# Routing tokens from unnormalised rows in a two-layer mixer and expert network

**Trace summary.** One profiled execution on the slowest core, in us unless ns is written; L12 is line 12 of the kernel. 1 busy time (PEld: TensorE's weight loads), 2 busy tenths in 40 slices (PEclk: granted clock), 3 DMA queues, 4 the chain that ended last, 5 costly groups with the idle time before them and its releaser, 6 DMA issues.

```text
span 902.2 us, 24821 instructions
## 1 busy us (share of the span) xinstructions
PE 761.2 (84%) x11021; PEld 572.5 (63%) x11021; DVE 290.4 (32%) x823; ACT 202.8 (22%) x366; POOL 1.5 (0%) x10
## 2 busy tenths in 40 slices
PE   3799999999597998667997999989668898789674
PEld 2486665676375766545775788858456687667553
DVE  0303121712631221101224399861552122112112
ACT  2214211422331112011222312340531121211100
POOL 0000000000000000000000000000000000000000
PEclk9899989999799999879999999999879999999978
DMA  9999757417969999999999685442219996999996
GB/s 354 379 394 336 265 212 274 158 37 311 398 247 419 421 419 420 420 421 417 421 385 364 208 294 186 187 173 108 93 48 420 421 417 283 369 416 424 416 422 243
DMA packets 70666, 284.18 MB, mean 315 GB/s; under 512 B 3520, under 2 KB 11840, under 8 KB 62016
## 3 DMA queue, kind: packets, MB, share of 16 engines
q1 hardware_dynamic: 70592, 283.05, 79.7%
HBM read 281.99 MB, written 1.05 MB: 314 GB/s over the span
## 4 chain that ended last, share of the span: by engine, by line
PE 65%; DMA 16%; DVE 8%; issue 4%; SPq 3%; ACT 2%; DVEq 0%; ACTq 0%
PE ps L829 15%; DMA ring<-w_down 8%; PE ps L845 8%; DMA ring<-w_gate 7%; PE ps L701 6%; PE ps L628 6%; PE ps L810 5%; PE ps L541 4%; PE ps L435 4%; PE ps L478 3%; SPq L402 3%; PE ps L838 2%; DMA ring<-ada_w 2%; DVE work L1261 2%; PE ps L682 1%
## 5 line engine op out<-in xcount | busy, mean ns | idle before, releaser
L829 PE MATMUL ps<-ring,work 128*32 128x128 f32 x4992 | 162.1, 286 | 43.5 <-DMA ring<-w_gate 18.0
L829 PEld LDWEIGHTS ps<-ring,work 128*32 128x32 f32 x4992 | 148.5, 115 | 58.7 <-issue 39.2
L1043 ACT ACTIVATE work<-ps 128x128 f32<-128x128 f32 x47 | 13.1, 278 | 364.2 <-PE ps L829 364.2
L1448 DVE TENSOR_TENSOR work<-ps,work 128x128 f32<-128x128 f32 x47 | 13.7, 291 | 224.9 <-PE ps L829 224.9
L810 PE MATMUL ps<-work 32*128 32x256 f32 x816 | 63.6, 418 | 9.6 <-issue 7.0
L1261 DVE SCALAR_TENSOR_TENSOR work<-work,vecs 128x256 f32<-128x256 f32 x176 | 70.0, 475 | 0.0
L845 PE MATMUL ps<-ring,work 128*32 128x256 f32 x992 | 62.9, 390 | 4.9 <-DMA ring<-w_down 3.9
L701 PE MATMUL ps<-hT,ring 128*128 128x256 f32 x256 | 58.0, 389 | 3.9 <-ACT hT L889 3.9
L1043 ACT ACT_TABLE_LOAD x47 | 60.3, 1283 | 1.2 <-issue 0.3
L701 PEld LDWEIGHTS ps<-hT,ring 128*128 128x128 f32 x256 | 49.3, 195 | 13.9 <-issue 6.8
L810 PEld LDWEIGHTS ps<-work 32*128 32x128 f32 x816 | 39.7, 193 | 26.3 <-issue 22.9
(11 more groups left out here) (251 smaller groups left out, 825.8 us busy)
## 6 DMA issues: line engine op xcount, KB each, us to landing
ring<-w_gate SPq DMA_DIRECT2D x32, 2048.0 KB, 24.2
ring<-ada_w SPq DMA_DIRECT2D x24, 2048.0 KB, 11.6
ring<-w_up SPq DMA_DIRECT2D x22, 2048.0 KB, 25.0
ring<-w_down SPq DMA_DIRECT2D x22, 2048.0 KB, 25.6
expert_slots<-w_up SPq DMA_DIRECT2D x10, 2048.0 KB, 28.2
expert_slots<-w_down SPq DMA_DIRECT2D x10, 2048.0 KB, 28.9
ring<-pw SPq DMA_DIRECT2D x8, 1024.0 KB, 13.9
ring<-w_uq SPq DMA_DIRECT2D x3, 1536.0 KB, 8.0
```

Source lines behind the costliest of these rows:

```text
L829: ins = mm(PS[BLK * q:BLK * q + BLK, i, 0:P], hgb[:, k, :], w[:, k, q * P:(q + 1) * P], start=(k == 0), stop=(k == KD - 1))
L1043: A(sg, PS[:, 0, 0:P], ACT.Silu).then_inc(silu_done[l], 1)
```

**Old kernel.**

| | before |
|---|---|
| time, median of 3 | 907.38 us (907.37 to 908.11) |
| profiled execution, own time | 904.27 us |
| its span, first to last instruction | 902.2 us |
| mean granted TensorE clock | 0.942 |
| TensorE matmul busy | 761.2 us (84%) |
| VectorE busy | 290.4 us (32%) |
| ScalarE busy | 202.8 us (22%) |
| chain that ended last, by engine | PE 65%, DMA 16%, DVE 8% |
| read from HBM | 281.99 MB |

**Computes.**

```python
for i in range(DEPTH):
    shift1, scale1, gate1, shift2, scale2, gate2 = jnp.split(mod_all[i][:, None, :], 6, axis=-1)
    h = rms_norm(x, norm1_g[i]) * (1 + scale1) + shift1
    y = mla_mixer(...) if i % 2 == 0 else conformer_conv_mixer(...)
    x = x + gate1 * y
    h = rms_norm(x, norm2_g[i]) * (1 + scale2) + shift2
    gates = route(h, router_w, router_bias)
    x = x + gate2 * moe_ffn(h, gates, w_gate[i], w_up[i], w_down[i])

def route(h, router_w, router_bias):
    scores = jax.nn.sigmoid(h @ router_w)
    biased = scores + router_bias
    # group of 4 experts with the largest sum of its two best; then the best 2 in it
    ...
    w = jnp.take_along_axis(scores, expert_idx, axis=-1)
    w = w / jnp.sum(w, axis=-1, keepdims=True)
    # gates: w at the picked experts, else 0

def moe_ffn(h, gates, w_gate, w_up, w_down):
    for e in range(N_EXPERTS):
        a = jax.nn.silu(h @ w_gate[e]) * (h @ w_up[e])
        out = out + gates[..., e:e + 1] * (a @ w_down[e])
    return out
```

**Modification.** The second norm of each layer is no longer made in `hT`. The router's weights are multiplied by the norm's gain, the logits come from `XT` as it is, and are scaled per token by the reciprocal root mean square, computed by ScalarE on the transposed rows; the shift's part of the logits is a matmul of its own. Transposes and logits of the first six feature blocks are issued inside the last quarter of the mixer's output projection. Gain, scale and shift are applied when the gathered rows are evicted from PSUM. Numbering the slots uses a scan over the picks, the gather's first half starts with the first half of the permutation, and the slot weights are made after the rows of the first block have been copied. Modulation products move: 12 and 13 into attention, 22 and 23 into the second route, 14 to 16 behind the logits.

```diff
-ADA_GROUPS = ((0, 4), (4, 12), (12, 18), (18, 24))
+ADA_GROUPS = ((0, 4), (4, 12), (12, 18), (18, 22), (22, 24))
...
-    first += [("uq", 0)] + ada(8) + [("uq", 1)] + ada(9) + [("uq", 2)] + ada(10, 11) + [("wo", 0)] + ada(12)
-    first += [("wo", 1)] + ada(13, 14, 15, 16, 17)
+    first += [("uq", 0)] + ada(8) + [("uq", 1)] + ada(9) + [("uq", 2)] + ada(10, 11, 12, 13)
+    first += [("wo", 0), ("wo", 1)] + ada(14, 15, 16, 17)
     second = [("pw1", 0)] + ada(18) + [("pw1", 1)] + ada(19) + [("pw1", 2)] + ada(20) + [("pw1", 3)]
-    second += ada(21, 22, 23) + [("pw2", 0), ("pw2", 1)]
+    second += ada(21) + [("pw2", 0), ("pw2", 1)] + ada(22, 23)
...
+            def token_rows(l, k):
+
+                pe.wait_ge(resid, 2 * KD * l + k + 1)
+                at = (k if k < 4 else k % 2) * P
+                for t in range(NT):
+                    ins = tr(tok_piece(t, max(k // 2 - 1, 0))[:, at:at + P], XT[:, k, t * P:(t + 1) * P], ident)
+                if k in (3, 5, 7):
+                    ins.then_inc(tok_done, 1)
+
+            def logits(k):
+
+                for t in range(NT):
+                    ins = mm(PS[:, 1, t * E:(t + 1) * E], XT[:, k, t * P:(t + 1) * P], rwg[:, k, :], start=False,
+                             stop=(k == KD - 1 and t == 1))
+                if k == KD - 1:
+                    ins.then_inc(logits_done, 1)
+
+            def shift_logits(l):
+
+                pe.wait_ge(rw_ready, l + 1)
+                for k in range(KD):
+                    mm(PS[:, 1, 2 * E:3 * E], mods[:, l, 24 + k:25 + k].to_broadcast([P, P]),
+                       V[:, VC["router_w"] + k * E:VC["router_w"] + (k + 1) * E], start=(k == 0), stop=False)
+                mm(PS[:, 1, 384:512], turn8[:], spread.rearrange("p j k q -> p (j k q)"), start=False, stop=False)
+
             def project(mx, i, x, ready):
                 u, half = (("wo", "pw2")[mx], i // 2), i % 2
                 w = unit_ap(u)
                 if half == 0:
                     wait_unit(pe, u)
+                if i == 3:
+                    for k in range(4):
+                        token_rows(mx, k)
+                    shift_logits(mx)
+                    for k in range(4):
+                        logits(k)
                 for m in range(2):
+                    if i == 3 and m == 1:
+                        for k in (4, 5):
+                            token_rows(mx, k)
+                            logits(k)
...
+                    if h in (5, 7):
+                        ada(12 + h // 7)
...
             def route(l):
-                n = 2 * l + 1
-                if l == 0:
-                    ada(13)
-                norm_sums(n)
-                if l == 0:
-                    ada(14)
-                    ada(15)
-                    ada(16)
-                for k in range(KD):
-                    pe.wait_ge(h_ready, 8 * n + k + 1)
-                    c = BLK * (k % 4)
-                    ins = mm(PS[c:c + BLK, 0, 0:T], V[:, VC["router_w"] + k * E:VC["router_w"] + k * E + BLK],
-                             hT[:, k, :], start=(k < 4), stop=(k >= 4))
-                ins.then_inc(logit_sums, 1)
-                for i in range(4):
-                    t, half = divmod(i, 2)
-                    for j in range(4):
-                        ins = tr(PS[:, HTOK_BANKS[i], j * P:(j + 1) * P],
-                                 hT[:, half * 4 + j, t * P:(t + 1) * P], ident)
-                    ins.then_inc(htok_done, 1)
-                    if i == 0:
-                        pe.wait_ge(logit_rows, l + 1)
-                        for t_ in range(NT):
-                            ins = mm(PS[:, 1, t_ * E:(t_ + 1) * E], small[:, LOGITS + t_ * P:LOGITS + (t_ + 1) * P],
-                                     sel[:, 0:E], start=True, stop=True)
-                        ins.then_inc(logits_done, 1)
-                if l == 0:
-                    ada(17)
+                for k in (6, 7):
+                    token_rows(l, k)
+                    logits(k)
+                for a in ((14, 15, 16), (22,))[l]:
+                    ada(a)
                 pe.wait_ge(picks_ready, l + 1)
                 picks = [small[:, 256 + t * E:256 + (t + 1) * E] for t in range(NT)]
                 b = PS[:, 1, :]
+                pos = b[:, 4 * E:6 * E].rearrange("p (t e) -> p t e", e=E)
                 for t in range(NT):
-                    ins = mm(b[0:E, 64:64 + P], picks[t], ones, start=(t == 0), stop=(t == NT - 1))
-                mm(b[:, 0:E], con_("before"), picks[0], start=True, stop=True)
-                mm(b[:, E:2 * E], con_("before"), picks[1], start=True, stop=False)
-                mm(b[:, E:2 * E], ones, picks[0], start=False, stop=True).then_inc(counts_done, 1)
-                pe.wait_ge(count_copied, l + 1)
-                c16, nblk = small[0:E, 512:512 + P], small[0:E, 640:641]
-                b = PS[:, 2, :]
-                mm(b[:, 0:E], c16, con_("tri16", E, 0, E), start=True, stop=True)
+                    mm(b[0:E, 128:129], picks[t], ones[:, 0:1], start=(t == 0), stop=(t == NT - 1))
+                mm(pos[:, 0, :], con_("before"), picks[0], start=True, stop=False)
+                mm(pos[:, 1, :], con_("before"), picks[1], start=False, stop=False)
+                mm(pos[:, 1, :], ones, picks[0], start=False, stop=False)
+                pe.wait_ge(prefix_ready, l + 1)
+                for t in range(NT):
+                    for s_ in range(NT):
+                        ins = mm(pos[:, t, :], ones, prefix(s_)[:, 0:E], start=False, stop=(t == s_ == NT - 1))
+                ins.then_inc(pos_done, 1)
+                ada((17, 23)[l])
                 pe.wait_ge(blocks_ready, l + 1)
-                mm(b[0:E, 64:65], con_("tri16", E, 0, E), c16[:, 0:1], start=True, stop=True)
-                mm(b[0:E, 65:66], con_("tri16", E, 0, E), nblk, start=True, stop=True).then_inc(offs_done, 1)
-
-                pe.wait_ge(htokl_ready, 4 * l + 4)
+                count, nblk = small[0:E, 645:646], small[0:E, 640:641]
+                mm(b[0:E, 129:130], con_("tri16", E, 0, E), count, start=True, stop=True)
+                mm(b[0:E, 130:131], con_("tri16", E, 0, E), nblk, start=True, stop=True).then_inc(offs_done, 1)
+
+                def gather(k, t, low):
+                    x = (htokl if low else htokh)[:, t, :].rearrange("p (q k) -> p k q", k=KD)[:, k]
+                    return mm(PS[:, GATHER_BANKS[k], :], x, perm[:, t, :], start=(t == 0 and not low),
+                              stop=(t == 1 and low))
+
+                pe.wait_ge(htokl_ready, 6 * l + 6)
+                pe.wait_ge(perm_ready, NT * l + 1)
+                for k in range(6):
+                    gather(k, 0, False)
+                    gather(k, 0, True)
+                pe.wait_ge(perm_ready, NT * l + 2)
                 for k in range(KD):
-                    if k == 0:
-                        pe.wait_ge(perm_ready, 2 * l + NT)
-                    if k >= 4:
-                        pe.wait_ge(gather_stored, 8 * l + k - 3)
-                    if k == 4:
+                    if k == 5:
                         pe.wait_ge(slots_ready, l + 1)
                         tb = small[0:E, 1024:1024 + NTAB]
-                        mm(PS[0:1, 3, 0:NTAB], ones[0:E, 0:1], tb, start=True, stop=True)
-                        mm(PS[:, 3, P:P + MAXB], ones[0:E, :], small[0:E, 1152:1152 + MAXB], start=True,
+                        mm(b[0:1, 256:256 + NTAB], ones[0:E, 0:1], tb, start=True, stop=True)
+                        mm(b[:, 320:320 + MAXB], ones[0:E, :], small[0:E, 1152:1152 + MAXB], start=True,
                            stop=True).then_inc(rows_done, 1)
-                    c = slice(k * P, (k + 1) * P)
-                    for t in range(NT):
-                        mm(PS[:, GATHER_BANKS[k % 4], :], htokh[:, t, c], perm[:, t, :], start=(t == 0), stop=False)
-                        ins = mm(PS[:, GATHER_BANKS[k % 4], :], htokl[:, t, c], perm[:, t, :], start=False,
-                                 stop=(t == NT - 1))
+                    if k >= 6:
+                        pe.wait_ge(gather_stored, KD * l + k - 5)
+                    for t in range(0 if k >= 6 else 1, NT):
+                        gather(k, t, False)
+                        ins = gather(k, t, True)
                     ins.then_inc(gather_done, 1)
-                if l == 0:
-                    ada_turn(2)
+                    if k == 6:
+                        ada_turn((2, 4)[l])
...
-                norm(2 * l + 1)
-                act_e.wait_ge(logit_sums, l + 1)
-                A(small[:, LOGITS:LOGITS + T], PS[:, 0, 0:T], ACT.Copy).then_inc(logit_rows, 1)
-                act_e.wait_ge(logits_done, l + 1)
-                A(small[:, 0:2 * E], PS[:, 1, 0:2 * E], ACT.Sigmoid).then_inc(scores_ready, 1)
-                for i in range(4):
-                    t, half = divmod(i, 2)
-                    act_e.wait_ge(htok_done, 4 * l + i + 1)
```

(211 more changed lines are left out.)

147 lines of the change are left out of this document (79 added, 68 removed).

**Forecast.** The prediction took the weight stream to carry both expert stages, behind a chain alternating between TensorE, ScalarE and VectorE. Its terms, 8.5 + 4.5 + 2 less about 2.5, gave 12.5 us won: 895.0 us, range 888 to 902.

**Outcome.** The kernel now needs 0.61% less time.

| | before | changed |
|---|---|---|
| time, median | 907.38 us | 902.0 us (900.65 to 903.17, 4 runs) |
| ratio to before, 95% interval | | 0.9939 (0.9922 to 0.9957) |
| profiled execution, own time | 904.27 us | 903.17 us |
| its span | 902.2 us | 901.3 us |

The change won 5.5 us (0.0061 of 907.38, interval 3.9 to 7.1), 12.5 had been forecast. Differences of a microsecond or two between single traces can be chance; where several kernels share the code of a stage, all of them are given.

What follows compares the result with a forecast made beforehand.

Steps and rivals of the forecast that it cites:

- What bounds the kernel: Both expert stages: carried by the weight stream, so an earlier restart should reach the end nearly in full.
- the late slot weights counted as free: After the gather's last eviction: waiting for it gives nothing for the stream's restart, but lets the first block start sooner.
- the gains ahead of it: Before the restart, first layer 8.5 us: scores about 5, picks and count about 1.5, low halves about 2.
- the 2.5 set aside: Attention and gathers: about 2.5 us lost to modulation products moved into attention and gathers at the lower clock.
- The first block sooner: Start of the expert stage: some 4 us sooner than 673.85; half counted in the second layer, none in the first.
- The scores: Route up to the scores: net about 5 us won in the first route, 1 us in the second.
- The insertion: Inside the last projection: 33 small TensorE operations added, at about 0.195 us each, about 6.5 us.

Runs made afterwards that it cites:

- the kernel before with the blocks' new signal alone: Kernel before, with each expert block's slot weights signalled apart from the rows and TensorE waiting on their own semaphore: ratio 1.0008 (0.9984 to 1.0032).

**Why the gain was less than half of what was forecast.**

The direction held and the size did not: 5.5 us came, 12.5 had been forecast, from 907.38 to 902.0 us (ratio 0.9939, interval 0.9922 to 0.9957). The main cause has two parts. The slot weights, put behind the gather's last eviction, kept the weight stream waiting, and made ahead of VectorE's wait for the table rows they gave 3.7 us back (ratio 0.9898, 0.9876 to 0.9919). The modulation products moved out of the second mixer let TensorE's clock fall, and idle products in their places gave 2.5 us back (ratio 0.9911, 0.9887 to 0.9936; this interval overlaps a little with the changed kernel's, while the stage itself shows 2.9 us). With the slot weights early and the real products back in their places the kernel took 10.9 us less than before (ratio 0.9880, 0.9853 to 0.9908), so 5.4 of the missing 7.0 us.

- **What bounds the kernel.** The forecast said that both expert stages are carried by the stream, so that an earlier restart reaches the end nearly in full. Its evidence was two entries of 35.0 and 33.8 us for a down projection on the chain of waits. They are the time from the issue of a transfer to its landing; TensorE itself never stood longer than 1.2 us for a down projection in the kernel before. In the first layer the step held: with the slot weights early the restart moved from 253.2 to 247.5 us and the first residual after the experts from 485.6 to 480.6, and the DMA share was 1.01 from 260 to 430 us in every trace. In the second it failed: the end came 227.7 to 228.4 us after the first block in the kernel before, the changed one and the one with the slot weights early, whether the stream had restarted 2.7 us after that block or 1.9 us before it. There the queue, some 70 us into the stage, waited 22.5 to 26.3 us for TensorE to free a slot, and went on 94 to 98 us after the first block; the rest, 134 to 135 us, was the same in all eight traces. A stream that restarts sooner comes to this stop sooner and gains nothing behind it. The row of DMA shares of the kernel before has this stop as a 6 among nines, in the slice from 744 to 767 us, while the first stage has nines alone behind its start. The late restart did cost something even there: in the four traces with the slot weights late TensorE waited 0.7 to 1.8 us for transfers between 700 and 760 us, in the other four not at all.

- **The step that failed first: the late slot weights counted as free.** The forecast said that their new place "gives nothing" for the restart and counted only the gains ahead of it, 8.5 us in the first layer. The gains ahead were near: the second half of the permutation was ready 6.5 us earlier (238.0 against 244.5 us), where 8.5 less the 2.5 set aside had been forecast. But the distance from there to the restart grew from 11.4 to 15.2 us, as it now holds 10.6 us up to the gather's last product, an eviction of 0.78 us, the copy of the rows and 3.4 us of weights in a row. 2.7 us were left of the 6.5. Part of this growth is the clock of that one trace: in two others with the same code in this stage the distance was 13.6 us and the restart came at 249.4 and 249.6 us, against 255.9 and 257.4 in two traces of the code before. With the weights early it was 10.5 us in both kernels that have them so; the late weights thus cost 3.1 to 4.7 us of restart. In the second layer the distance grew from 11.0 to 13.6 us, and was 9.0 and 9.2 with the weights early. VectorE had stood idle for 4.9 us while the first layer's gather ran, waiting for the table rows; there the weights cost nothing.

- **The first block sooner.** The forecast had it some 4 us sooner in each layer, worth nothing in the first and half in the second. It started 7.4 us earlier in the first layer, and as forecast that gave nothing. In the second, where the time follows it, it started only 0.3 us earlier, so the 2 us counted for it did not come.

- **The scores.** The forecast was 5 us won in the first route and 1 in the second. It gave no price to the passes over `hT` and the router product that went away; for its 5 and 1 they would have to be worth 7.6 and 8.9 us. Measured from the last projection's start to the scores: 45.1 us before and 40.0 after in the first, so 5.1, as forecast (38.3 in two traces with the same code at a clock of 1.00). In the second, 42.3 before and 43.7 after: 1.4 lost. There the projection with its inserted transposes and logits took 39.1 us against 29.1, where the same insertion cost 7.4 us in the first layer (35.4, against 28.0 without the modulation product that stood in it). The insertion had been forecast at 6.5, and at a clock of 1.00 that holds: it cost 5.7 us in the first layer (33.8 us in those two traces) and 6.0 in the second (35.1 us with the real products back). The rest, 1.7 and 4.0 us, came in traces with a lower clock in the projection, 0.85 and 0.93 in the first layer, 0.62 to 1.00 in the second. The idle products brought back only 0.7 of the 4.0.

- **The term that was missing: the clock in the second mixer.** No part of the sum spoke of this stretch. The change takes two modulation products out and moves the third. Behind a wait for VectorE, between 590 and 600 us, the granted clock was 0.75 and 0.56 where it had been 1.00. A group of layer-norm products there took 3.78 us against 1.99, the modulation product behind it 3.06 against 1.92, and from the first projection's end to the second's start it took 39.3 us against 36.4. Eight idle products in each of two of the old places brought 36.4 back, with the clock at 1.00 and the stream untouched, and won as much as the real products put back (ratio 0.9910, 0.9884 to 0.9935). This agrees with the Trainium skill, "TensorE: Matmul & The Clock Gate", section "What's actually happening", by which a gate sets the array's clock according to how busy the engine has been of late. The forecast did set 2.5 us aside for the attention's products and gathers at a lower clock; with the products in attention the last projection began 2.8 us later, in four other traces 1.5 to 2.6, in the slowest one 6.1.

- **What stays open.** In the changed kernel and its five variants the first expert stage took 232.4 to 234.9 us from the restart to the first residual, against 229.9 and 230.0 in the kernel before and in the kernel before with the blocks' new signal alone. In the changed kernel's trace that took all that was left of the earlier restart: the first residual came at 485.6 us against 485.8. About 1 us is a gap in TensorE's issue late in the stage, 2.3 to 2.9 us long against 1.3 and 1.4, for which the profile names no wait, and in some of the traces the clock falls behind it. The late gap of the changed kernel in the chain of waits:

```profile
447.72 2.34 issue
450.06 0.41 PE ps L862 x5
```

  The blocks' new signal alone did not lengthen the stage (230.0 us). What does was not found. A rule of the Trainium skill bears on it, "Runtime: NRT & Kernel Launch", section "Instruction fetch mechanics": a taken branch to a target outside the two pages held must wait for a fetch. No run here shows whether this gap is such a fetch.

**What to carry to other kernels.**

Before a late producer is moved behind other work, list everything that waits for it, the weight stream's reuse of its memory too, and look for idle time of its engine ahead of that work. An earlier restart of the stream and an earlier first block are worth different amounts in each stage: look whether the DMA share stays full through the whole stage or has a hole in which the queue waits for a slot, and not only at the transfers on the chain at its end. A transfer on the chain is shown from issue to landing, which is not how long the engine waited. Small products between two long waits of TensorE may be paying for their place by keeping the clock up; before moving them, read the granted clock in the stretch that they leave.

**What the runs showed of the hardware.**

- Eight products of 32 columns by 512 took 7.05 us in one column group and 1.92 us spread over four, a factor of 3.7. The Trainium skill, "TensorEngine Tiling (Array Packing)", section "When to Use Tiling", has a stationary operand of 32 columns as the case for fourfold column tiling; the trace agrees.
- The clock's price showed in single rows. In the changed kernel TensorE waited 3.8 us ahead of the second half of the layer norm's first sum, and its eight products took 3.78 us; in the kernel before, and with the idle products in four groups, it waited 2.3 us there, and they took 1.99 us. The same gather products took 7.34 us where they began at a granted clock of 0.50, and 5.74 us at 1.00.
